# Expert weights loaded as pairs of ring slots, with neighbouring row pairs in one partition

### Which function is being tuned?

```python
def expert_rows(args):                    # one block of up to 128 tokens, one expert
    xblk, e = args
    gu = xblk @ w_gate_up[e] + b_gate_up[e]          # (., 1024) @ (1024, 2048)
    gate, up = gu[:, :D_EXPERT], gu[:, D_EXPERT:]
    gate = jnp.minimum(gate, SWIGLU_LIMIT)
    up = jnp.clip(up, -SWIGLU_LIMIT, SWIGLU_LIMIT)
    act = (up + 1.0) * (gate * jax.nn.sigmoid(SWIGLU_ALPHA * gate))
    return act @ w_down[e] + b_down[e]               # (., 1024) @ (1024, 1024)
...
yb = lax.map(expert_rows, (xb, blk_e)).reshape(cap, D)
y = jnp.zeros((T + 1, D), jnp.float32).at[buf_tok].add(yb.astype(jnp.float32) * buf_w[:, None])[:T]
return x + y.reshape(B, S, D).astype(x.dtype)
```

### Which lines change?

A transfer now fills two neighbouring ring slots (2 MB). Of the 256 weight rows in it, partition p takes rows 2p and 2p+1, which lie next to each other in memory, where before it took row p of each tile of 128. A gate_up descriptor thereby covers 16 KB in place of 8 KB, and a down descriptor 8 KB in place of 4 KB. So that the products still pair equal rows, the transposes of the activations take every second column (`pair_cols`). Semaphores count pairs: a pair is waited for once, and is given back when its second slot has been read. At the start, the pairs go into the ring in another order and three of them, in place of eight single slots, ahead of the stores of the normalised rows.

```diff
+    LOADS = RING // 2
...
+        def pair_cols(j):
+
+            return slice(2 * P * (j // 2) + j % 2, 2 * P * (j // 2 + 1), 2)
...
-            def slot_copy(s, gate_up, down):
-                if s < KD:
-                    return ring[:, s, :], gate_up[s * P:(s + 1) * P, :]
-                j = 2 * (s - KD)
-                return (ring[:, s, :].rearrange("p (j n) -> p j n", j=2),
-                        down.rearrange("(j p) n -> p j n", p=P)[:, j:j + 2, :])
+            def pair_copy(s, gate_up, down):
+
+                slots = ring[:, 2 * s:2 * s + 2, :]
+                if s < KD // 2:
+                    return slots, gate_up[2 * P * s:2 * P * (s + 1), :].rearrange("(p j) n -> p j n", j=2)
+                j = 4 * P * (s - KD // 2)
+                return slots, down[j:j + 4 * P, :].rearrange("(s p j) n -> p s (j n)", p=P, j=2)
 
 
 
             branches, outs = (y_done, 4 * PAIRS), [chunk_used(CHUNKS - PAIRS + c) for c in range(PAIRS)]
 
-            def load_slots(pairs):
+            def load_pairs(pairs):
                 for s, used in pairs:
                     sp.wait_ge(*used)
-                    sp.dma_start(*slot_copy(s, w_gate_up[0, 0], w_down[0, 0])).then_inc(s_slot[s], 16)
-
-            load_slots([(3, branches), (7, branches)])
+                    sp.dma_start(*pair_copy(s, w_gate_up[0, 0], w_down[0, 0])).then_inc(s_pair[s], 16)
+
+            sp.wait_ge(*branches)
             sp.wait_ge(y_read, 4 + 4 * PAIRS)
             sp.dma_start(g2b, norm2_g[0].partition_broadcast(P)).then_inc(s_g2, 16)
-            load_slots([(8, outs[0]), (2, outs[1]), (9, outs[1]), (4, outs[2]), (10, outs[2]), (0, outs[3])])
+            load_pairs([(1, outs[1]), (4, outs[1]), (0, outs[3])])
             sp.dma_start(bdn, b_down[0]).then_inc(s_bdn, 16)
             for t in range(TT):
                 sp.wait_ge(hf_ready, t + 1)
                 sp.dma_start(hf_rows[t * P:(t + 1) * P, :], hf[:, t, :]).then_inc(hf_stored, 16)
             sp.dma_start(hf_rows[T:T + P, :], hf[:, 0, :]).then_inc(hf_stored, 16)
-            load_slots([(1, outs[3]), (5, outs[3]), (6, outs[3]), (11, outs[3])])
+            load_pairs([(2, outs[3]), (3, outs[3]), (5, outs[3])])
...
-                for s in range(RING):
-                    if s == KD - 1:
+                for s in range(LOADS):
+                    if s == KD // 2 - 1:
                         sp.wait_ge(gu_done, i * 2)
-                    elif s == RING - 1:
+                    elif s == LOADS - 1:
                         sp.wait_ge(down_done, i)
                     else:
-                        sp.wait_ge(slot_used, (i - 1) * (RING - 2) + s + 1 - (s > KD - 1))
-                    sp.dma_start(*slot_copy(s, gu, dn)).then_inc(s_slot[s], 16)
+                        sp.wait_ge(pair_used, (i - 1) * (LOADS - 2) + s + 1 - (s > KD // 2 - 1))
+                    sp.dma_start(*pair_copy(s, gu, dn)).then_inc(s_pair[s], 16)
...
-                        ins = pe.transpose(dst[:, a * E:(a + 1) * E], bias_raw[:, j * P:(j + 1) * P], ident[0:E, 0:E])
+                        ins = pe.transpose(dst[:, a * E:(a + 1) * E], bias_raw[:, pair_cols(j)], ident[0:E, 0:E])
...
-                    ins = pe.transpose(bank[:, 6 + half, (d % 4) * P:(d % 4) * P + n], xg_tok[0:n, d * P:(d + 1) * P],
+                    ins = pe.transpose(bank[:, 6 + half, (d % 4) * P:(d % 4) * P + n], xg_tok[0:n, pair_cols(d)],
...
-                        f = slice(j * P, (j + 1) * P)
+                        f, cols = slice(j * P, (j + 1) * P), pair_cols(j)
                         if cls == 0:
-                            ins = pe.transpose(bank[:, 2 + h, f], gu_tok[:, h, f], ident[:, :])
+                            ins = pe.transpose(bank[:, 2 + h, f], gu_tok[:, h, cols], ident[:, :])
                         else:
-                            pe.transpose(bank[:, h, f], gu_tok[:, h, f], ident[:, :])
-                            ins = pe.transpose(bank[:, 2 + h, f], gu_tok[:, 2 + h, f], ident[:, :])
+                            pe.transpose(bank[:, h, f], gu_tok[:, h, cols], ident[:, :])
+                            ins = pe.transpose(bank[:, 2 + h, f], gu_tok[:, 2 + h, cols], ident[:, :])
                     ins.then_inc(gu_t, 1)
 
                 def down(cls, j):
                     s = KD + j // 2
-                    if j % 2 == 0:
-                        pe.wait_ge(s_slot[s], 16 * (i + 1))
                     if j % 4 == 0:
+                        pe.wait_ge(s_pair[s // 2], 16 * (i + 1))
                         pe.wait_ge(act_ready, 2 * i + j // 4 + 1)
                     for b in range(2):
                         a_j = act[:, j, 0:WIDTHS[cls]]
                         out_ap = bank[b * HW:(b + 1) * HW, 4, :] if cls == 0 else bank[0:WIDTHS[cls], 4 + b, :]
                         at = (j % 2) * D + b * BW
                         ins = pe.matmul(out_ap, a_j, ring[:, s, at:at + BW], start=(j == 0), stop=(j == KF - 1))
-                    if j % 2 == 1 and j < KF - 1:
-                        ins.then_inc(slot_used, 1)
+                    if j == KF // 2 - 1:
+                        ins.then_inc(pair_used, 1)
                     return ins
 
                 def products(cls):
                     pe.wait_ge(xg_e, 2 * i + 2)
                     for k in range(KD // 2):
-                        pe.wait_ge(s_slot[k], 16 * (i + 1))
+                        if k % 2 == 0:
+                            pe.wait_ge(s_pair[k // 2], 16 * (i + 1))
                         gate_up(cls, k, 0)
-                        gate_up(cls, k, 1).then_inc(slot_used, 1)
+                        ins = gate_up(cls, k, 1)
+                        if k % 2 == 1:
+                            ins.then_inc(pair_used, 1)
                     pe.wait_ge(sel_ready, i + 2)
                     slots_of()
 
                     for k in range(KD // 2, KD):
-                        pe.wait_ge(s_slot[k], 16 * (i + 1))
+                        if k % 2 == 0:
+                            pe.wait_ge(s_pair[k // 2], 16 * (i + 1))
                         ins = gate_up(cls, k, 0)
                     ins.then_inc(gu_done, 1)
                     for k in range(KD // 2, KD):
                         ins = gate_up(cls, k, 1)
 
-                        ins.then_inc(slot_used if k < KD - 1 else gu_done, 1)
+                        if k == KD // 2 + 1:
+                            ins.then_inc(pair_used, 1)
+                        if k == KD - 1:
+                            ins.then_inc(gu_done, 1)
                         if k == KD // 2:
                             transpose_gu(cls, 0)
                     pe.wait_ge(yrow_ready, i + 1)
```

More of the change, by code:

```diff
@@ L286, in hybrid_layer @@
             sem("meta_rows"), sem("meta_loaded"))
-        s_slot = [sem(f"slot_loaded{s}") for s in range(RING)]
-        slot_used = sem("slot_used")
+        s_pair = [sem(f"slot_pair_loaded{s}") for s in range(LOADS)]
+        pair_used = sem("slot_pair_used")
         sel_ready, hf_stored, next_rows, x_gathered = (
```

### What did one profiled run look like?

The page is one execution under the profiler, slowest core; times in us unless marked ns, Lnnn a source line. Parts: engine busy times, 40 slices in busy tenths (PEclk is TensorE's granted clock), DMA queues, the critical chain, the costliest instruction groups (busy, mean ns, idle before and its releaser), DMA issues.

```text
span 1695.2 us, 25779 instructions
## 1 busy us (share of the span) xinstructions
PE 1576.9 (93%) x9003; PEld 866.4 (51%) x9004; DVE 484.7 (29%) x1297; ACT 407.4 (24%) x619; POOL 302.7 (18%) x194
## 2 busy tenths in 40 slices
PE   5999999899999799998999999999999999989996
PEld 5999988668889433332433333333333333323332
DVE  6065245640022322222222222322222212223221
ACT  4212244632221212212121112221211212221111
POOL 4234125446540201000000000000000010000000
PEclk9999999989999599999999999999999999999998
DMA  6111121223252689999999999999999999999994
GB/s 198 50 50 49 30 70 51 63 69 105 87 211 111 250 314 384 397 400 401 407 399 401 392 353 345 390 401 387 381 401 396 363 382 388 393 391 406 399 397 161
DMA packets 121816, 475.58 MB, mean 281 GB/s; under 512 B 11340, under 2 KB 46680, under 8 KB 88952
## 3 DMA queue, kind: packets, MB, share of 16 engines
q1 hardware_dynamic: 112920, 451.53, 68.2%
q0 software_dynamic: 7824, 23.60, 6.1%
q10 hardware_dynamic: 1040, 0.00, 0.0%
HBM read 457.28 MB, written 19.92 MB: 282 GB/s over the span
## 4 chain that ended last, share of the span: by engine, by line
PE 70%; DMA 16%; DVE 7%; issue 3%; ACT 2%; POOLq 1%; SPq 0%; POOL 0%; DVEq 0%; ACTq 0%
PE bank L1541 20%; PE bank L1567 17%; PE bank L1246 8%; PE bank L1248 8%; PE bank L1247 8%; DMA ring<-in_w_gate_up 7%; DMA y_acc<-work,idx 6%; DMA work<-hf_rows,idx_next 2%; PE bank L1500 1%; PE bank L1506 1%; PE bank L1553 1%; PE bank L1554 1%; PE bank L1551 1%; ACT work L824 1%; DVE work L1195 1%
## 5 line engine op out<-in xcount | busy, mean ns | idle before, releaser
L1541 PE MATMUL bank<-ring,work 128*32 128x512 f32 (+2 forms) x3968 | 593.5, 604 | 14.8 <-DMA ring<-in_w_gate_up 12.5
L1541 PEld LDWEIGHTS bank<-ring,work 128*32 128x32 f32 (+2 forms) x3968 | 171.9, 120 | 379.6 <-issue 348.6
L1567 PE MATMUL bank<-ring,work 128*64 128x512 f32 (+2 forms) x1024 | 352.2, 605 | 9.0 <-DVE work L1209 9.0
L1567 PEld LDWEIGHTS bank<-ring,work 128*64 128x64 f32 (+2 forms) x1024 | 115.2, 152 | 195.9 <-issue 193.7
L811 ACT COPY work<-bank 128x512 f32<-128x512 f32 x64 | 37.5, 585 | 479.1 <-PE bank L1541 479.1
L1170 DVE COPY sc<-sc 128x2 f32<-128x2 f32 x32 | 5.4, 169 | 459.9 <-POOLq L610 459.9
L1246 PE MATMUL bank<-buf_s,h_high 128*128 128x256 f32 x384 | 123.2, 321 | 2.9 <-DVE h_low L848 2.3
L1247 PE MATMUL bank<-buf_s,h_high 128*128 128x256 f32 x384 | 120.6, 314 | 0.0
L1248 PE MATMUL bank<-buf_s,h_low 128*128 128x256 f32 x384 | 120.5, 314 | 0.0
L580 POOL DMA_INDIRECT work<-hf_rows,idx_next x33 | 30.9, 936 | 412.1 <-issue 237.2
L607 POOL DMA_INDIRECT y_acc<-work,idx x16 | 25.2, 1578 | 435.2 <-issue 435.2
(11 more groups left out here) (284 smaller groups left out, 1990.4 us busy)
## 6 DMA issues: line engine op xcount, KB each, us to landing
ring<-in_w_gate_up SPq DMA_DIRECT2D x256, 1024.0 KB, 14.9
ring<-in_w_down SPq DMA_DIRECT2D x128, 1024.0 KB, 14.5
ring<-in_w_in SPq DMA_DIRECT2D x23, 1024.0 KB, 5.3
work<-in_x SPq DMA_DIRECT2D x8, 512.0 KB, 6.4
ring<-in_w_out SPq DMA_DIRECT2D x4, 1024.0 KB, 5.0
ring<-in_w_branch_b SPq DMA_DIRECT2D x4, 768.0 KB, 4.2
ring<-in_w_branch_a SPq DMA_DIRECT2D x4, 768.0 KB, 4.2
hf_rows<-work SPq DMA_DIRECT2D x5, 512.0 KB, 9.5
```

The costliest lines, as they stand in the source:

```text
L1541: ins = pe.matmul(bank[rows, b, :], xgT[:, k, slots], ring[:, k, cols * BW:(cols + 1) * BW], start=(k == 0), stop=(k == KD - 1))
L1567: ins = pe.matmul(out_ap, a_j, ring[:, s, at:at + BW], start=(j == 0), stop=(j == KF - 1))
```

### What were the times without the change?

| what | us |
|---|---|
| three runs | 1693.39, 1696.24, 1699.29 |
| median | 1696.24 |
| span of the profiled execution, first to last instruction | 1695.2 |
| PE busy with matmuls in that span | 1576.9 |
| VectorE busy | 484.7 |
| ScalarE busy | 407.4 |
| GpSimd busy | 302.7 |

### Faster or slower?

New time over old: 1.034, so slower.

With the change the kernel took 1755.87 us (median of four runs, 1753.82 to 1762.74) beside 1697.76 us before (four runs, 1693.39 to 1708.21): a ratio of 1.034, 95% interval 1.030 to 1.039. It became 58 us slower. The forecast was 1691 us, with 1716 as the upper end.

A forecast was written before the change was run, and what follows sets the result against it. The prediction took the expert loop as bound by the DMA engines and almost as tightly by TensorE. From 1696 us it took 10 for faster weight transfers and added 5 for coarser pairs: 1691 us, range 1668 to 1716.

The forecast's parts named there:

- The DMA engines as the bound: In the expert loop, DMA engines bound the kernel, 98% busy between 1000 and 1100 us, TensorE almost as tightly.
- 43 us as what faster transfers can return: TensorE's matmuls waited 30.5 + 12.5 us for gate and up weights, about all that faster transfers can return.
- Fewer packets, a higher rate: Weight loads: 16 KB packets at 424 GB/s, so the engines need 955 us in place of 976, 21 us less.
- The 10 us counted for it: Half of the 21 us saved on weight transfers, since PE holds part of the expert loop in any case.
- Coarser pairs, 5 us: Weight ring: twelve slots work like ten or eleven, so engines rest a little where large items follow small; 5 us charged.
- Transposes with a stride, "cost nothing": Transposes that read every second column were expected to cost nothing.
- Gathers and scatters behind longer packets: They queue between packets of twice the length; 32 items 1 us later each, nothing back: near 1720 us; no separate chance.
- the rival: The strongest way to the slower side, delayed gathers and scatters, near 1720 us; slower overall had chance 0.34.
- The 10.2 us of waits for rows: PE's waits for gathered rows in seven places before the change, quoted with the slower case.

### Why was the prediction wrong?

**The main cause.** The 16 KB packets of the gate and up weights delay the small indirect transfers that share the DMA engines with them, and in narrow items (64 rows) TensorE waits for those. With only the packets cut back to 8 and 4 KB, each pair then filled by two transfers and everything else of the change kept, the kernel took 1723.55 us where the change took 1755.87: 32 of the 58 us. With only the gate and up packets cut back it took 1718.98 us. In a narrow item behind a narrow one the scatter went from 8.5 to 9.5 us and the gather from 7.8 to 10.4, and TensorE waited for the rows. In one behind a wider item the scatter went from 10.7 to 12.3 us, and TensorE waited longer for the row numbers that follow it. Behind such waits its granted clock was lower: in the narrow items the lower level was granted for 81.9 us, 37.5 before. With the scatters left out, which cuts the chain, the kernels after and before were 17.8 us apart and not 58.

**The DMA engines as the bound, and 43 us as what faster transfers can return.** The 43 us count one wait twice: they add 30.5 us at TensorE's weight loads and 12.5 us at its matmuls, and the second lie inside the first. In the kernel before, for instance, both ended at 791.49 us, on one transfer (start us, us, what, idle before and releaser):

```profile
791.49 0.20 PEld L1541 LDWEIGHTS bank<-ring,work 128*64 128x64 f32 x4 [2.59 <-DMA ring<-in_w_gate_up]
791.49 1.08 PE L1541 MATMUL bank<-ring,work 128*64 128x512 f32 x4 [1.70 <-DMA ring<-in_w_gate_up]
```

So the waits come to 30.5 us and not 43. They did vanish, none is left after the change, but they gave nothing back. In narrow items a second limit of nearly the same length stood behind them: scatter, row numbers, gather, transposes, 26 us in one such item of the kernel after. The engines' share in the loop then fell from 1.01 to 0.96. The forecast's sum asked what TensorE waits for now, and not what it would wait for next.

**Fewer packets, a higher rate.** This step held: about 424 GB/s was estimated for 16 KB, and 426 and 429 were measured in windows without gathers, against 417 with 8 KB. The 10 us counted for it did not come.

**Coarser pairs, 5 us.** Held: pairs alone, with the old rows and packets, took 1704.73 us beside 1698.58, 6 us more, and TensorE's matmuls waited 20.7 us for gate and up weights in place of 12.5.

**Transposes with a stride, "cost nothing".** Wrong: a term put at nothing without a reason. The stride alone took 1711.57 us beside 1698.58, 13 us. The transposes read their data as TensorE's weights, and the weight loads went from 140 to 209 and 215 ns. Items of 96 rows, in which TensorE waited neither for rows nor for row numbers, became 0.4 us longer in the changed kernel.

**Gathers and scatters behind longer packets, the way to the slower side, priced at 1 us an item and 1720 us.** The mechanism was the right one and this is the step that failed, in its size and its place: the sum of 1691 us had no term for it, and the rival's price was too small. The delay is not spread over 32 items. Items of 96 rows hide it (+0.4 us, the stride), narrow ones pay 3.2 us each (28.16 to 31.40), 52 us for the 16; with short packets they took 29.10. The 10.2 us of waits for rows that the forecast quoted were only a third of the sign: the 20.3 us that TensorE waited at the transposes for row numbers belonged to the same chain.

Single costs do not add up fully: 32 for the packets, 13 for the stride and 6 for the pairs make 51 of 58 us. Stride and pairs together, with short packets, cost 25 us (1723.55 beside 1698.58), not 19. Where these 6 to 7 us lie was not separated. Nor was it tried to let the narrow items' transposes go ahead of the row numbers, on which they wait by the order of VectorE's program.

### What carries over to other kernels?

Before transfers are made larger, look for small indirect transfers on the same engines and ask what each of them releases: their delay grows with the length of the packets they take turns with, here from 3.7 to 5.9 us for the rows of one gather, and it costs time where a chain of them is as long as the work that should hide it. When two limits of nearly equal length bind one loop, relief of one is worth only the difference; cut the loop into items by size and see which limit each size has. A layout that saves descriptors is paid for by whoever reads it with a stride, here TensorE's weight loads, so price that read as well.

### What did the runs show of the hardware?

Reading every second float32 column made the weight load of a 128x128 transpose 209 ns in place of 140, and that of the rows' transposes 215 in place of 140. The Trainium skill, "SBUF — State Buffer", section "Door 1: The DMA port swizzle", has lines of 16 bytes in the memory and says that one can stride for free up to 4 float32 elements. The trace does not agree for this read: a stride of two elements cost half as much again.

The queue of the small transfers and that of the weights passed about as many packets each, whatever their length. A gather's 96 packets of 4 KB stood beside 99 of 8 KB and were through in 3.7 us; beside 95 of 16 KB they took 5.9 us.

A wait of 4.58 us by TensorE was followed by a granted clock of 0.59 over the next 6 us, and the 16 matmuls behind it took 5.14 us in place of 3.61. The same narrow item before the change, from 1209.3 to 1235.9 us, had a granted clock of 1.00 throughout, with a wait of 2.2 us. Two other narrow items before it, with waits of 2.3 and 2.4 us at the same place, had 0.94.
